# The norm ahead of w_up in a fused two-block layer: squares in four parts, a first k-tile from prepared parts, two crossed tiles, idle products, and square sums folded on VectorE

### What does this kernel compute?

```python
def rmsnorm(x, g):
    xf = x.astype(jnp.float32)
    y = xf * lax.rsqrt(jnp.mean(jnp.square(xf), axis=-1, keepdims=True) + NORM_EPS)
    return (y * g.astype(jnp.float32)).astype(x.dtype)

# first block: h = x + rmsnorm(y, norm_post); h = h + sigmoid(h @ ple_w_gate) * (p @ ple_w_proj)
# second block, one layer:
    h = rmsnorm(x, g[0])
    proj = h @ w_in[l]
    ...
    mixed = jnp.sum(gates * up, axis=2) @ w_out[l]
    x = x + rmsnorm(mixed, g[1])
    h = rmsnorm(x, g[2])
    m = jnp.square(jax.nn.relu(h @ w_up[l])) @ w_down[l]
    x = x + rmsnorm(m, g[3])
```

### What does the change do?

Ahead of `w_up` (norm "out"): the last `w_out` tile's four groups of 128 rows are squared as one pair, a third and a fourth part instead of two pairs, the fourth in a bank of its own. The pair is folded into the running squares on VectorE. TensorE sums the parts with two products for each, and spreads the reciprocal by using the column itself, broadcast, as the stationary operand against the identity, without the diagonal matrix that VectorE built. The first k-tile of `u3` is made on VectorE from `x*gain2` and `y*gain2`, which ScalarE prepares earlier. The first tiles of the two `w_up` chunks are crossed: all products with the first high part of both, then those with the low part, then the second k-tile. Ten products whose result nobody reads are issued, four ahead of the row and six behind it.

All norms: VectorE folds the 512 columns of squares to 256 ahead of TensorE's sums, so two products per norm are left where there were four (norm "1": twelve), and the diagonal matrix is gone. In the RG-LRU stage, the steps of the last chunk's gates lie further apart in the plan.

```diff
@@ -213,6 +214,8 @@
 
 
 NORM_DELAY = 7
+BUSY_ROOT = 4
+BUSY_FIRST = 6
 GAP = 3
 UNITS_SCORE = [(0, tuple(range(h, h + 4)), P) for h in range(0, IDX_HEADS, 4)] + \
...
@@ -340,6 +344,7 @@
         ups = [("wide", "w_up", half * (MLP // 2) + c * CHUNK, "u3", KT) for c in range(hidden_chunks)]
         if half == 0:
             p.chunk_pair(*ups[:2], (("up", half, 0), ("up", half, 1)), delay=NORM_DELAY)
+            p.crossed = len(p.tiles) - KT
             p.chunk(*ups[2], s=2, evac=("up", half, 2), delay=1)
         for c in range(3 if half == 0 else 0, hidden_chunks):
...
@@ -382,19 +387,17 @@
     elif name == "i_gate":
         c = args[1]
         for n, stage in enumerate(("decays", "tanhs", "one_less", "root_m", "scans")):
-            p.at(step + n + 1, stage, c)
+            p.at(step + (n + 1 if c < 3 else (1, 2, 3, 5, 7)[n]), stage, c)
         if c < 3:
             conv(c + 1, 6 if c < 2 else 8)
         for b in range(2):
-            p.at(step + (11, 11, 13, 6)[c] + b, "gated", 2 * c + b)
+            p.at(step + (11, 11, 13, 9)[c] + b, "gated", 2 * c + b)
     elif name == "gate":
         p.at(step + 1, "silu", args[1])
     elif name == "gated":
         p.at(step + 1, "g_low", args[0])
     elif name == "y_last" and args[1] == "1":
-        p.at(step + 1, "y_sums", "1")
-        p.at(step + 1, "cols", "1")
-        p.at(step + 2, "y_row", "1")
+        p.at(step + 1, "sums", "1")
         for j in range(KT // 2):
             p.at(step + 2 + 2 * j, "residual1", j)
...
@@ -429,10 +434,14 @@
         for b in range(2):
             p.at(step + 1, "mix_low", args[2], b)
     elif name == "y_last" and args[1] == "out":
+        p.at(step - 3, "first_parts")
+        p.at(step - 2, "fold_start")
+        p.at(step + 1, "residual3_rest")
         p.at(step + 15, "load_gain_row")
         for j in range(KT // 2):
-            p.at(step + max(2 * j - 1, 0), "residual3", j)
+            p.at(step + max(2 * j - 2, 0), "residual3", j)
             p.at(step + KT - 2 + 5 * j // 8, "square3", j)
+        p.at(step + KT + 2, "fold", "3")
         p.at(step + KT + 3, "sums", "3")
     elif name == "up":
...
@@ -484,7 +493,7 @@
 def residual_events(plan):
 
     return [("1", j) for j in range(KT // 2)] + [("2", c, b) for c in range(4) for b in range(2)] + \
-        [("3", j) for j in range(KT // 2)]
+        [("3", "second")] + [("3", j) for j in (1, 0, *range(2, KT // 2))]
 
 
...
@@ -950,11 +963,33 @@
                         e.wait_ge(tile_done, step + 1)
                     square_buf_free(("last", phase, b))
                     square(("last", phase, b), flat(acc[s][b][:, :, :]))
-                if phase == "out":
-                    cols(phase)
                 for b in range(2):
                     y_gained(s, b, 3, "norm_post" if phase == "1" else "gain1").then_inc(
                         evac_a.up("y_last", phase, b), 1)
+
+            def first_parts():
+
+                e.wait_ge(mixed.sem, mixed.at(3, 1))
+                e.activation(tmp[0][:, 0:T], x[:, 0, :], ACT.Copy, scale=v_of("gain2", 0)).then_inc(first_made.up("x"), 1)
+                e.wait_ge(evac_a.sem, evac_a.at("y", "out", 0, 0))
+                e.activation(tmp[0][:, T:2 * T], y[:, 0, :], ACT.Copy, scale=v_of("gain2", 0)
+                             ).then_inc(first_made.up("y"), 1)
+
+            def out_last(step, chunk):
+
+                s = chunk.set
+                e.wait_ge(half_done.sem, half_done.at("out"))
+                e.wait_ge(summed.sem, summed.at("out", 2, 1))
+                e.activation(tmp[2][:, :], flat(acc[s][0][:, :, :]), ACT.Square).then_inc(squared.up("last", "out", 0), 1)
+                e.wait_ge(half_done.sem, half_done.at("out", "third"))
+                e.activation(tmp[3][:, 0:T], acc[s][1][:, 0, :], ACT.Square).then_inc(squared.up("last", "out", 1), 1)
+                e.wait_ge(tile_done, step + 1)
+                e.activation(tmp[3][:, T:2 * T], last_quarter, ACT.Square).then_inc(squared.up("last", "out", 2), 1)
+                cols("out")
+                y_gained(s, 0, 3, "gain1").then_inc(evac_a.up("y_last", "out", 0), 1)
+                for n, half in enumerate((acc[s][1][:, 0, :], last_quarter)):
+                    ins = e.activation(y[:, KT - 2 + n, :], half, ACT.Copy, scale=v_of("gain1", KT - 2 + n))
+                ins.then_inc(evac_a.up("y_last", "out", 1), 1)
...
@@ -1104,6 +1139,10 @@
                                  ).then_inc(mix_hi_made.up(c, b), 1)
 
             def residual3(j):
+                if j == 0:
+                    e.wait_ge(x_added.sem, x_added.at("3", "second"))
+                    gained_hi("3", 1)
+                    return
                 e.wait_ge(x_added.sem, x_added.at("3", j))
                 for d in range(2):
...
@@ -1290,13 +1333,36 @@
                 for d in range(2):
                     gained_lo("1", 2 * j + d)
 
+            def fold(key):
+
+                if key == "1":
+                    for b in range(2):
+                        e.wait_ge(squared.sem, squared.at("last", key, b))
+                        if b:
+                            e.wait_ge(own.sem, own.n)
+                        else:
+                            e.wait_ge(summed.sem, summed.raised)
+                        e.tensor_tensor(squares[:, :], squares[:, :], tmp[2 + b][:, :], ALU.add).then_inc(own.up(), 1)
+                    e.wait_ge(own.sem, own.n)
+                else:
+                    e.wait_ge(summed.sem, summed.raised)
+                e.tensor_tensor(squares[:, 0:T], squares[:, 0:T], squares[:, T:2 * T], ALU.add).then_inc(folded.up(key), 1)
+
+            def fold_start():
+
+                e.wait_ge(summed.sem, summed.at("out", 2, 1))
+                e.tensor_tensor(squares[:, 0:T], squares[:, 0:T], squares[:, T:2 * T], ALU.add).then_inc(own.up(), 1)
+
+            def fold_last():
+                e.wait_ge(squared.sem, squared.at("last", "out", 0))
+                for d in range(2):
+                    e.wait_ge(own.sem, own.n)
+                    ins = e.tensor_tensor(squares[:, 0:T], squares[:, 0:T], tmp[2][:, d * T:(d + 1) * T], ALU.add)
+                    ins.then_inc(own.up() if d == 0 else folded.up("out"), 1)
+
             def cols(key):
                 e.wait_ge(root_made.sem, root_made.at(key))
-                e.reciprocal(rstd_col[:, :], rstd_col[:, :]).then_inc(own.up(), 1)
-                e.wait_ge(own.sem, own.n)
-                e.tensor_tensor(rstd_diag[:, :, :], c_of("ident").unsqueeze(1).broadcast_to([P, TOK_TILES, P]),
-                                rstd_col[:, :].unsqueeze(2).broadcast_to([P, TOK_TILES, P]), ALU.mult
-                                ).then_inc(diag_made.up(key), 1)
+                e.reciprocal(rstd_col[:, :], rstd_col[:, :]).then_inc(inverted.up(key), 1)
 
             def decay_start():
...
@@ -1414,13 +1480,14 @@
                 e.wait_ge(p_hi_made, 1)
                 low(p_lo[:, :, :], p32[:, :], p_hi[:, :, :]).then_inc(p_lo_made, 1)
 
-            def residual_pair(key, phase, j):
+            def residual_pair(key, phase, j, between=lambda: None):
                 buf = tmp[j % 2]
                 e.wait_ge(row_made.sem, row_made.at(phase))
                 if j >= KT // 2 - 2:
                     e.wait_ge(evac_a.sem, evac_a.at("y_last", phase, 1))
                 e.tensor_tensor(rows(buf), y[:, 2 * j:2 * j + 2, :],
                                 misc[1][:, 0:T].unsqueeze(1).broadcast_to([P, 2, T]), ALU.mult).then_inc(own.up(), 1)
+                between()
                 e.wait_ge(own.sem, own.n)
                 xs = flat(x[:, 2 * j:2 * j + 2, :])
...
@@ -1431,8 +1498,35 @@
                 low(h_lo[:, 2 * j:2 * j + 2, :], flat(x[:, 2 * j:2 * j + 2, :]), h_hi[:, 2 * j:2 * j + 2, :]
                     ).then_inc(h_lo_made.up(j), 1)
 
+            def first_operand():
+
+                whole, part = tmp[0][:, 0:T], tmp[0][:, T:2 * T]
+                e.wait_ge(first_made.sem, first_made.at("y"))
+                e.wait_ge(row_made.sem, row_made.at("out"))
+                e.tensor_tensor(part, part, misc[1][:, 0:T], ALU.mult).then_inc(own.up(), 1)
+                e.wait_ge(own.sem, own.n)
+                e.tensor_tensor(u3_hi[:, 0, :], whole, part, ALU.add).then_inc(first_made.up("hi"), 1)
+                e.tensor_tensor(whole, whole, part, ALU.add).then_inc(own.up(), 1)
+                e.wait_ge(first_made.sem, first_made.at("hi"))
+                e.wait_ge(own.sem, own.n)
+                e.tensor_tensor(u3_lo[:, 0, :], whole, as32(u3_hi[:, 0, :]), ALU.subtract
+                                ).then_inc(u_lo_made.up("3", 0), 1)
+
+            def residual_single(kt, event):
+                buf = tmp[0][:, kt * T:(kt + 1) * T]
+                e.wait_ge(u_lo_made.sem, u_lo_made.at("3", 0))
+                e.tensor_tensor(buf, y[:, kt, :], misc[1][:, 0:T], ALU.mult).then_inc(own.up(), 1)
+                e.wait_ge(own.sem, own.n)
```

(168 more changed lines are left out.)

### What did one profiled run look like?

The page is one execution under the profiler, slowest core; times in us unless marked ns, Lnnn a source line. Parts: engine busy times, 40 slices in busy tenths (PEclk is TensorE's granted clock), DMA queues, the critical chain, the costliest instruction groups (busy, mean ns, idle before and its releaser), DMA issues.

```text
span 1941.8 us, 34522 instructions
## 1 busy us (share of the span) xinstructions
PE 1918.9 (99%) x15122; PEld 1847.8 (95%) x15122; DVE 1163.2 (60%) x1372; ACT 964.0 (50%) x1211; POOL 0.2 (0%) x4
## 2 busy tenths in 40 slices
PE   8999999999999999999999999999999999999997
PEld 8999999999999999999999999999988889998886
DVE  6777766765866756555555555675544445555544
ACT  6777755554444544444444445465543445444442
POOL 0000000000000000000000000000000000000000
PEclk9999999999999999999999999899999999999999
DMA  7566565555544665666665656466655566665553
GB/s 268 175 194 189 184 209 169 185 187 187 174 153 150 187 200 192 195 195 195 189 197 181 207 194 196 145 209 179 194 187 193 193 191 194 194 196 194 189 192 130
DMA packets 191606, 365.62 MB, mean 188 GB/s; under 512 B 11320, under 2 KB 17760, under 8 KB 191328
## 3 DMA queue, kind: packets, MB, share of 16 engines
q1 hardware_dynamic: 189728, 360.59, 58.4%
q10 hardware_dynamic: 1728, 2.83, 0.5%
HBM read 361.27 MB, written 2.11 MB: 187 GB/s over the span
## 4 chain that ended last, share of the span: by engine, by line
PE 98%; DVE 1%; ACT 0%; issue 0%; DMA 0%; DVEq 0%; ACTq 0%
PE acc L1858 92%; PE misc L1858 5%; ACT w_hi L809 0%; DVE w_lo L1268 0%; DMA vec<-in_vec 0%; PE misc L2147 0%; PE misc L2124 0%; DVE y L1718 0%; DVE hs L1395 0%; ACT u_hi L817 0%; DVE tmp L1718 0%; DVE y L1673 0%; DVE tmp L1405 0%; ACT t_buf L911 0%; ACT a_buf L906 0%
## 5 line engine op out<-in xcount | busy, mean ns | idle before, releaser
L1268 DVE TENSOR_TENSOR w_lo<-stage,w_hi 128x1024 fp32r<-128x1024 f32 (+1 forms) x681 | 828.0, 1220 | 694.4 <-ACT w_hi L809 694.0
L809 ACT ACTIVATE w_hi<-stage 128x1024 fp32r<-128x1024 f32 (+1 forms) x681 | 715.6, 1057 | 789.9 <-PE acc L1858 757.0
L1858 PE MATMUL acc<-u_hi,w_hi 128*128 128x256 f32 x3056 | 851.6, 279 | 9.9 <-DVE w_lo L1268 7.2
L1858 PE MATMUL acc<-u_lo,w_hi 128*128 128x256 f32 x3056 | 848.0, 277 | 0.0
L1858 PE MATMUL acc<-u_hi,w_lo 128*128 128x256 f32 x3056 | 847.9, 277 | 0.0
L1858 PEld LDWEIGHTS acc<-u_hi,w_hi 128*128 128x128 f32 x3056 | 575.4, 188 | 13.8 <-DVE w_lo L1268 7.2
L1858 PEld LDWEIGHTS acc<-u_hi,w_lo 128*128 128x128 f32 x3056 | 576.7, 189 | 0.0
L1858 PEld LDWEIGHTS acc<-u_lo,w_hi 128*128 128x128 f32 x3056 | 575.8, 188 | 0.1
L1858 PE MATMUL acc<-w_hi,hid_lo 128*128 128x512 f32 x512 | 201.7, 394 | 0.0
L1858 PE MATMUL acc<-w_lo,hid_hi 128*128 128x512 f32 x512 | 200.7, 392 | 0.0
L1858 PE MATMUL acc<-w_hi,hid_hi 128*128 128x512 f32 x512 | 198.7, 388 | 0.0
(11 more groups left out here) (245 smaller groups left out, 2080.5 us busy)
## 6 DMA issues: line engine op xcount, KB each, us to landing
stage<-in_w_up SPq DMA_DIRECT2D x128, 512.0 KB, 3.8
stage<-in_w_down SPq DMA_DIRECT2D x128, 512.0 KB, 3.5
stage<-in_w_in SPq DMA_DIRECT2D x104, 512.0 KB, 3.4
stage<-in_w_gate SPq DMA_DIRECT2D x96, 512.0 KB, 3.8
stage<-in_a_in SPq DMA_DIRECT2D x63, 512.0 KB, 4.1
stage<-in_w_branch SPq DMA_DIRECT2D x48, 512.0 KB, 4.5
stage<-in_a_out SPq DMA_DIRECT2D x32, 512.0 KB, 4.4
stage<-in_ple_gate SPq DMA_DIRECT2D x32, 512.0 KB, 4.4
```

The costliest lines, as they stand in the source:

```text
L809: e.activation(w_hi[:, buf, a:b], stage[:, slot, a:b], ACT.Copy).then_inc(w_hi_made.up(n, h), 1)
L1268: e.tensor_tensor(w_lo[:, buf, a:b], stage[:, slot, a:b], as32(w_hi[:, buf, a:b]), ALU.subtract).then_inc(w_lo_made.up(n, h), 1)
L1858: return e.matmul(o_, lhs, rhs, start=start, stop=stop, skip_group_check=True)
```

### What were the times without the change?

| | before |
|---|---|
| median of 3 runs | 1939.29 us |
| runs, lowest to highest | 1936.08 to 1940.17 us |
| profiled execution, its own time | 1944.09 us |
| its span in the trace | 1941.8 us |
| granted TensorE clock, mean (1.0 is full) | 0.994 |
| PE busy | 1918.9 us (99%) |
| PEld (weight loads) busy | 1847.8 us (95%) |
| VectorE (DVE) busy | 1163.2 us (60%) |
| ScalarE (ACT) busy | 964.0 us (50%) |
| mean DMA rate | 188 GB/s |

### Did it help?

The edit hardly moved the run time (-0.41%).

| | before | after |
|---|---|---|
| median | 1937.56 us (15 runs) | 1927.16 us (15 runs) |
| lowest to highest | 1934.80 to 1942.82 us | 1925.28 to 1938.17 us |
| profiled execution: time / span | 1944.09 / 1941.8 us | 1925.28 / 1923.5 us |
| mean granted TensorE clock in it | 0.994 | 0.998 |

The ratio of after to before is 0.9959, 95% interval 0.9948 to 0.9971: faster by 0.3 to 0.5%. Two things must be known before the traces are set side by side. The profiled execution of before is 6.5 us above its median, so the spans differ by 18.3 us where the medians differ by 10.4. And the times of after lie in two groups: ten runs from 1925.3 to 1927.4 us and five from 1935.7 to 1938.2, with nothing between.

A forecast was written before the change was run, and what follows sets the result against it. TensorE, busy 99% of the span, was taken as the bound. Gains of 4.0 + 2.8 + 3.8 = 10.6 us, less a little for the second k-tile's wait, gave 1929.5 us, between 1925.5 and 1935.5.

The forecast's parts named there:

- a shorter stop at norm "out": At norm "out", the first w_up product starts near 1216.8 instead of 1220.83 us: 4.0 us gained.
- the clock behind it: Behind norm "out", idle products and shorter stops hold TensorE's clock; some 28 products at 0.1 us more give back 2.8 us.
- fewer sum records elsewhere: Folds take 20 records from norm "1", 4 each from "0", "2" and "3": 32 at 0.12 us, 3.8 us gained.
- the gates of the RG-LRU block: Later gate steps of the last chunk, or the crossed tiles, make TensorE wait some 15 us: about 1944 us; slower 0.03.
- The two steps behind the root: At norm "out": root to multiply 1.6 us instead of 2.26, multiply to first product about 0.9 instead of 2.62.
- The step ahead of the root: At norm "out": narrower last square and 4 sum records instead of 16 let the root start near 1214.3, not 1215.95 us.
- the two crossed tiles giving back their buffers together: At w_up: both tiles freeing weight buffers together, or the later gates, make TensorE wait some 15 us, about 1944 us.

### Why was the prediction right, and which of its steps missed?

The forecast was 1929.5 us by three gains: a shorter stop at norm "out" (4.0 us), the clock behind it (2.8 us) and fewer sum records elsewhere (3.8 us). The kernel went from 1937.56 to 1927.16 us, 10.4 us less. The total was right, but in part by luck: up to the 384th product of w_up norm "out" gave 5.8 us where its two terms make 6.8, and a gain of 2.2 us at the gates of the RG-LRU block, which the prediction had feared as a loss, was not in the sum. TensorE's pace at full clock, worth 9 us, was not in it either.

**Main cause.** The gain is the sum of three places, and no single one carries it. Against the trace before, the changed kernel spent 5.1 us less at norm "out", 2.2 us less at the last RG-LRU gates and, with its folded sums, 2.2 to 2.7 us less in norm "1" than two traces whose sums were unfolded and whose clock did not fall (3.7 less than the one trace before, whose clock fell). Norm "2" gave 0.4 us by the same comparison, and the stage of norm "3", where norm "out" still has its effect, 1.2 us. Together that is 11.1 to 11.6 us, beside the 10.4 of the medians. Undoing the folds alone gave 1939.8 us, undoing the wider spacing of the gates alone 1938.3 us. Keeping only what the change does at norm "out" (and the missing diagonal matrix in all norms) gave 1942.8 us, 0.25% slower than the kernel before (interval 0.09 to 0.41%), although its trace shows 4.7 us gained there. In the traces, what keeps these from adding up is the pitch of TensorE's products: 9.1 us hang on whether the stream behind norm "3" runs at 0.113 or 0.118 us a product. That the medians differ for the same reason is likely and not shown, with one trace for each kernel.

**The shorter stop: right, 3.5 us instead of 4.0.** From last square to first w_up product 7.42 us became 3.96. The two steps behind the root came out as estimated or better: from root to the first multiply 2.23 us became 1.33, from there to the product 2.62 became 1.03. The step ahead of the root was mis-sized: from last square to root 2.57 us became 1.60 where 0.9 was forecast, because the last part's sums stand behind those of the folded pair, and these waited for VectorE (its fold's two adds took 0.88 us in a row): the last square ended at 1201.66 us and its sums began at 1202.25.

**The clock: 2.7 us came back for 2.8, and the pitch took some of it again.** It was forecast that idle products hold the clock and give back 2.8 us. The clock did hold at 1.00, and the 28th w_up product came 6.16 us sooner behind the last square than before (7.16 against 13.32 us), the first 3.46 us sooner: 2.7 us came back. But the products behind then ran at 0.117 us (469 in 55.0 us), where before they had run at 0.113 for the first 18 us behind the stretch at half clock: the 144th came only 5.67 us sooner and the 384th 5.83, against 6.8 forecast for stop and clock. With the ten idle products taken out the clock fell to half for 3.4 us and the 28th product was 1.55 us later than with them, but the products behind ran at 0.113 us, the 384th came at the same time (49.06 and 49.09 us behind the last square), and the kernel took 1925.3 us. So in these traces the idle products are worth nothing in the end: the shorter stop had already cut the stretch at half clock from 10.2 to 3.4 us, and the slower pitch behind them ate the rest. Why their trace has the slower pitch there is open.

**Fewer sum records: 3.8 us forecast, more found.** The count was right (72 records became 28, of which norm "out" had 24 before and has 12 now), and the price of 0.12 us fits: 20 records were worth 2.2 to 2.7 us in norm "1", four 0.4 us at norms "2" and "3". What was missed is that the clock can fall behind 24 one-column records in a row. In norm "1" TensorE was busy throughout, and still the clock fell to half for 3.4 us in the trace before; the 122 us behind ran at 0.118 us a product. Of the four traces with unfolded sums the clock fell in two. Where it fell, norm "1" and the stage behind it took 5.9 us longer than in another execution of the same code. In the five traces with folded sums it never fell there. So the fold takes away its records, 2.2 to 2.7 us, in every trace, and a further 5.9 us where the clock would have fallen. How often that is in executions without a trace is not known.

**The gates: wrong side.** The wider spacing of the last RG-LRU chunk's steps, or else the two crossed tiles giving back their buffers together, was named as the strongest way to a slower kernel, with some 15 us of waits that no row gave. Behind the crossed tiles the trace after shows no wait of TensorE at all, and the wider spacing was a gain. The waits before showed TensorE waiting three times for a weight split between 247 and 256 us, 1.8 us beyond the pitch in all; with the old spacing put back two of these stops and the whole 2.2 us returned. That row was in the trace beforehand and was left out of the sum.

**The pitch: not foreseen.** Five of fifteen executions of the changed kernel took about 10 us more than the others. Of the kernels with a part undone, the two with the old spacing of the gates had traces in which all the products of w_up behind norm "3", but for short stretches between transposes, ran at 0.118 us; so did the kernel before with two f32 products added behind the row of norm "3", which took 1947.3 instead of 1937.2 us. That kernel shows that 10 us can turn on this alone. That the five slower executions of the changed kernel are of this kind is inferred from the size, since none of them has a trace here. The nine traces show the way to either pitch at norm "3": the stream comes to it at 0.113 or 0.118 us; the norm's one-column sums turned it over in five traces and left it in four; the row then turned it in each of the six without an added block. What decides the pitch that a run brings there, and whether the sums turn it, stays open: with the same kind of block added to the changed kernel without idle products, one block and two blocks gave both groups of times.

### What carries over to other kernels?

Read the waits of the bottleneck engine over the whole span before costing a change: three short waits at a place that the diff only rescheduled were worth 2.2 us, beside 5.1 us at the place that it was about. Divide a busy window by its number of products: 99% busy hid 4% of speed. When parts of a change are undone one by one on a kernel like this, compare stage by stage in the traces and look at the single times, as a median can move by 10 us for a reason far from the edit.

### What did the runs show of the hardware?

- **Two pitches at full clock.** The same stream of 128x128 by 128x256 products, each with its weight load, ran at 0.113 or at 0.118 us a product (1414 or 1360 in 160 us), for stages of up to 180 us, with no wait in the records and a granted clock of 1.00 in both. Blocks of four f32 records of 128 columns turned it over (all eight blocks of transposes in each trace); eight such records in a row turned it once (two traces). Products of 512 columns ran at 0.229 us from start to start in every trace, whichever pitch the products around them had. The Trainium skill, "TensorE: Matmul & The Clock Gate", section "Back-to-back issue gap", says that in a stream of loads and products the spacing is set by both, pipelined. By that section's formula for a single product an estimate for 256 columns is 109 ns; neither pitch here is that, and the measured ones decide.
- **A busy TensorE can lose its clock.** 24 one-column records in a row, 2.5 us without a gap, were followed by 3.4 us at 1.2 GHz in two of four traces; 4 such records never were, in five. The Trainium skill, "TensorE: Matmul & The Clock Gate", section "What's actually happening", calls the number of matmuls at the slow clock "run-variable" for one and the same kernel. The traces of this case agree and go further: two executions of the same code differ in whether the clock fell at all.
- **The length of a stretch at half clock is not in proportion to the stop.** Behind a stop of 7.4 us from last square to first product it was 10.2 us (two traces), behind one of 4.0 us 3.4 us (three traces), and with ten idle products in the stop 0 us (four traces).
